# Attention values of two heads at a time in two row halves of a PSUM bank, with finer waits in front of the forgetting heads' values

## The edit

1. Forgetting heads: the values wait tile by tile of keys (order 0, 1, 3, 2) where they waited for all copies at once; they go to bank 1, for the last pair bank 2, where they went to bank 5. The wait for the previous pair's output moves behind the first transposes; ScalarE makes a panel's high part after the output copy and not before the turned copies.
2. Latent and local heads: values by pairs after each second head, V stationary (64 columns), turned probabilities moving (128 columns), head 0 of the pair to rows 0 to 63 and head 1 to rows 64 to 127 of bank 5. ScalarE copies the bank out to `yv`, four transposes (`back`) turn it to tokens after the next panel, and VectorE scales two heads. `prt` and `sinv` hold more heads, and squares of the group norm go to other tiles.
3. Five warming matmul calls at the start where there were three.

```diff
-            def fox_values(it, v):
+            def fox_values(it, v, b):
-                for e in range(2):
-                    pe.wait_ge(*fx_c[e].at(it, "E2"))
-                    pe.wait_ge(*fx_o[e].at(it, "E"))
-                for j in range(TT):
+                for j in (0, 1, 3, 2):
                     at, n = KEYS_AT[j], S - j * P
                     for e in range(2):
-                        last = pe.matmul(bank[5][HALVES[e], j * P:S], v_fox[:, j, v(e)], fpt[:, e, at:at + n],
-                                         start=j == 0, stop=j == TT - 1)
+                        if j == 0:
+                            pe.wait_ge(*fx_c[e].at(it, "E0"))
+                            pe.wait_ge(*fx_c[0].at(it, "E2"))
+                        elif j == 1:
+                            pe.wait_ge(*fx_o[e].at(it, "E"))
+                        elif j == 2:
+                            pe.wait_ge(*fx_c[e].at(it, "E2"))
+                        last = pe.matmul(bank[b][HALVES[e], j * P:S], v_fox[:, j, v(e)], fpt[:, e, at:at + n],
+                                         start=j == 0, stop=j == 2)
...
                     col_panel(bank[0][:], at)
-                    if not first:
-                        pe.wait_ge(*fx_l.at(it - 1, "YL"))
                     fox_transposes(it, 0)
                     fox_scores(it, 1)
                     if first:
                         pe.wait_ge(*ret_end.at(l * RH + RH - 1, "G1"))
+                    else:
+                        pe.wait_ge(*fx_l.at(it - 1, "YL"))
                     col_panel(bank[1][:], at + 1)
...
                     fox_transposes(it, 1)
-                    fox_values(it, v)
+                    if not last_pair:
+                        pe.wait_ge(*fx_q.at(it + 1, "K"))
+                    fox_values(it, v, VALUES[last_pair])
...
-            def mla_values(m, h):
-                it = m * MH + h
+            def mla_values(m, pair):
+
+                it = m * MH + 2 * pair + 1
                 pe.wait_ge(*mla_ev.at(it, "E2"))
                 pe.wait_ge(*mla_dve.at(it, "E"))
                 for qt in range(TT):
+                    q = slice(qt * P, (qt + 1) * P)
                     for j in range(qt + 1):
                         blk = FIRST_BLOCK[qt] + j
-                        last = pe.matmul(bank[5][:, HEAD_OUT + qt * M_V:HEAD_OUT + (qt + 1) * M_V],
-                                         prt[:, blk * P:(blk + 1) * P], vm[:, j, h * M_V:(h + 1) * M_V],
-                                         start=j == 0, stop=j == qt)
-                last.then_inc(mla_pe.sem, 1)
+                        for i in range(2):
+                            h = 2 * pair + i
+                            last = pe.matmul(bank[5][HALVES[i], q], vm[:, j, h * M_V:(h + 1) * M_V],
+                                             prt[:, i, blk * P:(blk + 1) * P], start=j == 0, stop=j == qt)
+                last.then_inc(mla_v.sem, 1)
+
+            def back(o, values, copied, pair):
+
+                pe.wait_ge(*copied.at(pair, "Y"))
+                for t in range(TT):
+                    last = pe.transpose(o[:, t * P:(t + 1) * P], yv[:, t * P:(t + 1) * P], ident)
+                last.then_inc(values.sem, 1)
...
                 for h in range(MH):
                     it = m * MH + h
+                    if h == 3:
+                        pe.wait_ge(*mla_o.at(m * 2, "O1"))
                     fill(m, h)
+                    if h == 2:
+                        bank_free(m, h + 1)
+                        back(bank[FILL_BANK[h + 1]], mla_v, mla_y, m * 2)
                     pe.wait_ge(*mla_ex.at(it, "X"))
-                    if h:
-                        pe.wait_ge(*mla_dve.at(it - 1, "O"))
+                    if h % 2:
+                        pe.wait_ge(*mla_ev.at(it - 1, "E2"))
+                        pe.wait_ge(*mla_dve.at(it - 1, "E"))
                     transposes(pr[:, h % 2, :], mla_pe.sem)
...
-                    mla_values(m, h)
+                    if h % 2:
+                        mla_values(m, h // 2)
...
-            for _ in range(3):
+            for _ in range(5):
                 pe.matmul(bank[7][:], rstd[:, 0:P], rstd[:], start=True, stop=True)
...
+                def values_copied(values, st, pair):
+                    act.wait_ge(*values.at(pair, "V"))
+                    act.activation(yv[:], bank[5][:], ACT.Copy).then_inc(st.sem, 1)
...
-            def normalised(dst, h, st):
-
-                dve.tensor_tensor(dst[:, :, h * SDH:(h + 1) * SDH],
-                                  bank[5][:, HEAD_OUT:HEAD_OUT + TT * SDH].rearrange("p (t c) -> p t c", c=SDH),
-                                  sinv[:, h % 2, :].rearrange("p (t c) -> p t c", c=1).to_broadcast([P, TT, SDH]),
-                                  ALU.mult).then_inc(st.sem, 1)
+            def normalised(dst, values, st, pair, o):
+
+                dve.wait_ge(*values.at(pair, "B"))
+                for i in range(2):
+                    h = pair % 2 * 2 + i
+                    dve.tensor_tensor(dst[:, :, h * SDH:(h + 1) * SDH],
+                                      o[:].rearrange("p (t c) -> p t c", c=P)[:, :, i * SDH:(i + 1) * SDH],
+                                      sinv[:, h, :].rearrange("p (t c) -> p t c", c=1).to_broadcast([P, TT, SDH]),
+                                      ALU.mult).then_inc(st.sem, 1)
```

More of the change, by code:

```diff
@@ L323, in build @@
         lsg = sb("lsg", [P, 2, 10 * P], F32, qkv_mem)
+        prt_mem = ExitStack()
+        prt = sb("prt", [P, 2, 10 * P], F32, prt_mem)
+        prt_mem.close()
         spl_mem = ExitStack()
-        prt = sb("prt", [P, 10 * P], F32, spl_mem)
+        gap("spl", 10 * P * 4, spl_mem)
         spl = sb("spl", [P, 10 * P], F32, spl_mem)
@@ L329, in build @@
         spo = sb("spo", [P, 10 * P], F32R, qkv_mem)
-        pr = lsg
+        pr, yv = lsg, ssq
         smx = sb("smx", [P, 2, TT], F32, qkv_mem)
@@ L333, in build @@
         ssum = sb("ssum", [P, 2, TT], F32, qkv_mem)
-        sinv = sb("sinv", [P, 2, TT], F32, qkv_mem)
+        sinv = sb("sinv", [P, 4, TT], F32, qkv_mem)
         esk = sb("esk", [P, 2, TT], F32, qkv_mem)
@@ L440, in build @@
         mla_ex = Steps(sem("mla_exp_act"), "X")
-        mla_pe = Steps(sem("mla_values_pe"), "T0", "T1", "T2", "V")
-        mla_dve = Steps(sem("mla_values_dve"), "E", "R", "O")
-        mla_ev = Steps(sem("mla_values_act"), "E0", "E2")
+        mla_pe = Steps(sem("mla_turned_probs_pe"), "T0", "T1", "T2")
+        mla_v = Steps(sem("mla_values_pe"), "V", "B")
+        mla_y = Steps(sem("mla_values_act"), "Y")
+        mla_o = Steps(sem("mla_out_dve"), "O0", "O1")
+        mla_dve = Steps(sem("mla_values_dve"), "E", "R")
+        mla_ev = Steps(sem("mla_turned_probs_act"), "E0", "E2")
         swa_hi = Steps(sem("swa_operands_act"), "K", "Q0", "Q1")
@@ L450, in build @@
         swa_ex = Steps(sem("swa_exp_act"), "X", "K")
-        swa_pe = Steps(sem("swa_values_pe"), "T0", "T1", "V")
-        swa_dve = Steps(sem("swa_values_dve"), "E", "Q", "R", "O")
-        swa_ev = Steps(sem("swa_values_act"), "E0")
+        swa_pe = Steps(sem("swa_turned_probs_pe"), "T0", "T1")
+        swa_v = Steps(sem("swa_values_pe"), "V", "B")
+        swa_y = Steps(sem("swa_values_act"), "Y")
+        swa_o = Steps(sem("swa_out_dve"), "O0", "O1")
+        swa_dve = Steps(sem("swa_values_dve"), "E", "Q", "R")
+        swa_ev = Steps(sem("swa_turned_probs_act"), "E0")
         sb_sc = Steps(sem("stick_scores_pe"), "Z")
@@ L490, in build @@
         KEYS_AT = (0, 512, 1024, 896)
+        VALUES = (1, 2)
         HEAD_OUT = 2 * P
@@ L893, in swa_turn, with swa_values @@
                     last.then_inc(swa_pe.sem, 1)
-            def swa_values(m, h):
-                it = m * SWH + h
+            def swa_values(m, pair):
+                it = m * SWH + 2 * pair + 1
                 pe.wait_ge(*swa_ev.at(it, "E0"))
@@ L899, in swa_values @@
                 for qt in range(TT):
+                    q = slice(qt * P, (qt + 1) * P)
                     for j in range(max(qt - 1, 0), qt + 1):
                         blk = 2 * qt + j - qt + 1
[L902 to L906, removed]
+                        for i in range(2):
+                            last = pe.matmul(bank[5][HALVES[i], q], vtm[:, j, SDH * pair:SDH * (pair + 1)],
+                                             prt[:, i, blk * P:(blk + 1) * P], start=j == max(qt - 1, 0), stop=j == qt)
+                last.then_inc(swa_v.sem, 1)
             def stick_scores(m, h):
@@ L948, in stick_values, with bank_free @@
                 last.then_inc(sb_pe.sem, 1)
-            def fill(m, c):
+            def bank_free(m, c):
                 it = m * 2
@@ L958, in fill @@
                 pe.wait_ge(*free[c])
+            def fill(m, c):
+                bank_free(m, c)
                 col_panel(bank[FILL_BANK[c]][:], At(0, SECOND + m * LAYER2 + BT_CONV + c))
@@ L1077, in hybrid @@
```

(94 more changed lines are left out.)

## The computation

```python
def forgetting_attention(q, k, v, log_f):        # 8 heads of 64
    ...
        p = jax.nn.softmax(logits, axis=-1)
        return jnp.einsum('bhqk,bhkd->bhqd', p.astype(v.dtype), v)
def causal_softmax_attention(q, k, v):           # latent heads: 4 of 64
    ...
        p = jax.nn.softmax(sc, axis=-1)
        return jnp.einsum('bhqk,bkhd->bqhd', p, vf)
def swa_sink_attention(q, k, v, sinks):          # local heads: 4 of 64, window 128, keys of one and the tile before
    ...
    probs = jax.nn.softmax(jnp.concatenate([scores, sink], axis=-1), axis=-1)[..., :-1]
    out = jnp.einsum('bnhgqk,bnkhd->bnqhgd', probs, vv)
```

## Where the time went without the edit

| | before |
| --- | --- |
| time, median of 3 runs | 2823.67 us (2823.51 to 2823.70) |
| the profiled execution, its own time | 2823.37 us |
| its span | 2821.4 us |
| TensorE matmuls busy | 2801.6 us (99%), 13156 instructions |
| TensorE weight loads busy | 2316.1 us (82%) |
| VectorE busy | 1476.5 us (52%) |
| ScalarE busy | 1042.1 us (37%) |
| chain that ended last | PE 94%, DVE 2%, ACT 2%, DMA 1%, issue 1% |
| granted TensorE clock, mean of the span | 0.999 |

### Profiler output for the unedited kernel

The page is one execution under the profiler, slowest core; times in us unless marked ns, Lnnn a source line. Parts: engine busy times, 40 slices in busy tenths (PEclk is TensorE's granted clock), DMA queues, the critical chain, the costliest instruction groups (busy, mean ns, idle before and its releaser), DMA issues.

```text
span 2821.4 us, 35474 instructions
## 1 busy us (share of the span) xinstructions
PE 2801.6 (99%) x13156; PEld 2316.1 (82%) x13156; DVE 1476.5 (52%) x2176; ACT 1042.1 (37%) x1646; POOL 0.2 (0%) x4
## 2 busy tenths in 40 slices
PE   9999999999999999999999999999999999999998
PEld 7888888878888888888888887888888888888887
DVE  5445255675554425444344567554442565666565
ACT  4232124364232322232223345332222344754474
POOL 0000000000000000000000000000000000000000
PEclk9999999999999999999999999999999999999999
DMA  4322232212222232223223221222323221122112
GB/s 150 104 89 99 88 127 89 73 55 91 96 97 96 97 104 87 99 89 104 97 87 121 82 68 62 97 96 97 100 93 104 97 90 45 46 97 91 55 50 82
DMA packets 69503, 253.38 MB, mean 90 GB/s; under 512 B 7712, under 2 KB 7840, under 8 KB 69152
## 3 DMA queue, kind: packets, MB, share of 16 engines
q1 hardware_dynamic: 67824, 245.41, 25.6%
q10 hardware_dynamic: 1584, 6.64, 0.7%
HBM read 249.92 MB, written 2.10 MB: 89 GB/s over the span
## 4 chain that ended last, share of the span: by engine, by line
PE 94%; DVE 2%; ACT 2%; issue 1%; DMA 1%; ACTq 0%; SPq 0%; DVEq 0%
PE bank L553 26%; PE bank L555 26%; PE bank L554 26%; PE bank L666 1%; PE bank L668 1%; PE bank L667 1%; PE bank L934 1%; PE bank L1138 1%; PE bank L747 1%; PE bank L845 1%; DMA raw<-stream 1%; PE bank L945 1%; PE bank L857 1%; PE bank L1140 1%; PE bank L1139 1%
## 5 line engine op out<-in xcount | busy, mean ns | idle before, releaser
L553 PE MATMUL bank<-xh,wh 128*128 128x512 f32 x2368 | 932.3, 394 | 2.8 <-DVE start_l L2517 2.8
L555 PE MATMUL bank<-xh,wl 128*128 128x512 f32 x2368 | 922.8, 390 | 0.0
L554 PE MATMUL bank<-xl,wh 128*128 128x512 f32 x2368 | 922.1, 389 | 0.0
L1767 DVE TENSOR_TENSOR wl<-raw,wh 128x1024 fp32r<-128x1024 f32 x460 | 560.4, 1222 | 305.4 <-ACT wh L1253 302.4
L1253 ACT ACTIVATE wh<-raw 128x1024 fp32r<-128x1024 f32 x460 | 482.7, 1051 | 377.5 <-PE bank L555 224.3
L553 PEld LDWEIGHTS bank<-xh,wh 128*128 128x128 f32 x2368 | 445.2, 188 | 95.8 <-DVE start_d L2516 3.6
L555 PEld LDWEIGHTS bank<-xh,wl 128*128 128x128 f32 x2368 | 444.8, 188 | 93.2
L554 PEld LDWEIGHTS bank<-xl,wh 128*128 128x128 f32 x2368 | 445.3, 188 | 91.8 <-issue 1.7
L1278 ACT ACTIVATE sa<-ta 128x512 f32<-128x512 f32 x88 | 55.7, 632 | 637.7 <-DVE ta L1807 637.7
L1807 DVE TENSOR_TENSOR ta<-bank,rstd 128x512 f32<-128x512 f32 x88 | 60.8, 691 | 436.0 <-PE bank L555 435.9
L553 PE MATMUL bank<-uh,wh 128*128 (+1 forms) x704 | 274.0, 389 | 0.4 <-DVE wl L1767 0.4
(11 more groups left out here) (422 smaller groups left out, 2880.3 us busy)
## 6 DMA issues: line engine op xcount, KB each, us to landing
raw<-stream SPq DMA_DIRECT2D x460, 512.0 KB, 3.3
dec<-decay ACTq DMA_DIRECT2D x2, 1024.0 KB, 6.4
out<-x SPq DMA_DIRECT2D x3, 512.0 KB, 2.6
x<-x_t ACTq DMA_DIRECT2D x2, 512.0 KB, 6.3
x<-x_t SPq DMA_DIRECT2D x2, 512.0 KB, 8.2
rp<-rope ACTq DMA_DIRECT2D x2, 512.0 KB, 7.8
g_post<-rows ACTq DMA_DIRECT2D x2, 512.0 KB, 3.6
ffraw<-ff_w ACTq DMA_DIRECT2D x2, 428.0 KB, 10.2
```

Of the source, the lines that this page charges most:

```text
L553: pe.matmul(o, wh[:, s, c], rhs_h, start=first, stop=False)
L554: pe.matmul(o, wh[:, s, c], rhs_l, start=False, stop=False)
L555: return pe.matmul(o, wl[:, s, c], rhs_h, start=False, stop=last)
L1767: dve.tensor_tensor(wl[:, at.slot, :], raw[:, at.raw, :], wh[:, at.slot, :].bitcast(F32), ALU.subtract).then_inc(split_lo, 1)
```

## Timing with the edit

Change in run time: -0.38%.

| | before | after |
| --- | --- | --- |
| time, median of 6 runs each | 2823.46 us (2822.20 to 2823.70) | 2812.31 us (2812.06 to 2813.64) |
| ratio, 95% interval | | 0.9962 (0.9952 to 0.9972) |
| the profiled execution, its own time | 2823.37 us | 2813.64 us |
| its span | 2821.4 us | 2811.9 us |
| TensorE matmuls busy | 2801.6 us | 2794.4 us |

The change takes 11.1 us off, 0.4%. The profiled execution after is the slowest of its six, so its span is 9.5 us shorter, not 11.1.

The account below looks back on a forecast made before the run. TensorE was taken to bound the kernel, its matmuls busy 2801.6 of 2821.4 us. The terms -5.5 - 6 + 1 - 1.2 summed to about 12 us less, 2812 us, range 2806 to 2818 us.

Parts of the forecast that it names:

- Forgetting heads, forecast 5.5 us less: Before the values of all eight pairs TensorE stood 6.7 us for the last copies; 5.5 us were expected back.
- The step that the first key tile's 512 columns cover the wait for the last copies: Forgetting heads' values: the first key tile needs only the earlier copies, its 512 columns cover the rest of 6.7 us.
- one new wait, for the key load on bank 1: Forgetting heads' values: a new wait for the key load may keep some of the 5.5 us; no separate size.
- Latent and local heads, forecast 6 us less net: Values by pairs: 10 us less at the value instructions, 4 us more for turning back, net 6 us less.
- the time of a value instruction: Latent and local values: estimated 85 ns without tails, so 272 instructions cost 23 us where they cost 33.3.
- the old pace: Latent and local values before: about 121 and 125 ns an instruction, said to be set by the 128-column weight load.
- The way back: Latent and local heads: turning back costs 32 transposes at 126 ns, 4 us more.
- The copy out: Latent and local heads: copy out and scaling hide behind the next panel, as ScalarE and VectorE have room.
- The new waits: Latent and local heads: an allowance of 1 us, given beside the copy out and scaling.
- Start, forecast 1.2 us less: Before the first panel: two more warming calls fill the 2.8 us gap and keep TensorE at pace, 1.2 us less.
- The strongest way to end slower: Latent and local values: halves don't overlap, 7 us more, plus some 2 us waits in eight pairs; 2840 us; slower 0.04.
- The 134 ns: Value instruction without overlap of the row halves: a quarter of the 537 ns of unpaired 512-column latent score instructions.

## Looking back

### Why the prediction came out right in its total, and where its steps missed

The time forecast was 2812 us, the measured one 2812.31 us. That it came so close is luck: the total hides two misses that cancelled, 5.5 us from the forgetting heads that never came and some 5 us from the latent and local heads that were not forecast. The main cause of the measured 11.1 us is that the values of two latent or local heads run on TensorE at the same time.

**The main cause: two heads' values overlap on TensorE.** Before, each value instruction loaded 128 columns of turned probabilities as weights and moved 64 columns of V, one every 112 ns. The change loads V (64 columns) and moves the probabilities, with two heads alternating between the two row halves of the output bank. The same 272 instructions went from 33.3 to 16.6 us of busy time. With this part alone the kernel took 2815.42 us, 8.3 us less than before, and its hybrid layers gave 10.1 us in the trace. With the same instructions issued head after head, so that neighbours write the same half, they took 28.4 us and the kernel 2824.67 us: the whole gain was gone. The trace tells why. Within one head the instructions start every 109 ns in either order, so swapping the operands by itself took only 3 ns off the 112; what it does is to leave the other half of the columns free. The rest of the gain is that the other head's instructions run beside them in the alternating order, 40 in the 2.40 us that 20 took before. (By busy time head after head shows 104 ns an instruction against 121 before; most of that comes from 40 instructions sharing one tail and from the two heads' overlap where they meet, not from the swap.) The Trainium skill names the pair of steps in "TensorEngine Tiling (Array Packing)", section Performance Considerations: swap the stationary and streaming operands and tile the columns twofold when the streamed side has 64 columns. The Trainium skill's same page, section Overview, gives up to twice the rate for that. The runs agree, with 33.3 us against 16.6, and add that the order of issue decides whether the factor is had.

**Forgetting heads, forecast 5.5 us less: missed; they gave nothing.** The step that the first key tile's 512 columns cover the wait for the last copies held: of the 6.7 us of waits before the values 0.4 were left, and each pair's next panel started some 0.75 us earlier. What failed was the assumption that TensorE then keeps the lead. The next pair's maxima, exponentials, scaling and transposes form a chain through VectorE and ScalarE that was only just hidden behind the panel, and TensorE came to its end too early: 5.4 us of waits stood before the transposes instead. VectorE made both low parts of the next weight tiles (1.2 us each) before the maxima, as in the kernel before, where nobody waited for it, and the change had moved ScalarE's high part, which the second one needs, later still. With that second low part put behind the maxima the waits went without replacement and the kernel took 2805.39 us, 6.9 us less; with the high part alone moved back it took 2810.65 us. The forecast named one new wait, for the key load on bank 1; the trace shows 0.4 us at most in all before the values, and the one that mattered stood in a part of the stage that the forecast never looked at.

**Latent and local heads, forecast 6 us less net: right in mechanism, mis-sized.** The term was the time of a value instruction, set to 85 ns from the forgetting heads' 128-column instructions, which show 103 ns with their tails. It measured 60 to 62 ns, so the values gave 16.7 us of busy time and not 10. The row that the 85 ns came from would have told: 3.3 us in eight groups of four is 0.41 us a group, of which 0.27 us is the length of the last instruction, so an estimate from it is 46 ns for each of the three steps between starts. The tail was most of the 103 ns, and only 18 were taken off. The forecast also put the old pace down to the 128-column weight load alone; with that load halved and no overlap the step is still 109 ns. The way back cost 4.8 us and not 4: four transposes by themselves take 150 ns each, since a short group bears its own tail, where ten in a row took 126. The copy out (0.6 us on ScalarE) and the scaling did hide behind the next panel: no wait for either stands in TensorE's list. The new waits, allowed for with 1 us, were 0.8 us, at the transposes of x, where the removed values used to hide ScalarE's copy. The profiled execution lost 1.7 us more to a granted clock of 0.51 over 3.4 us. 16.7 - 4.8 - 0.8 - 1.7 leaves 9.4 us, and the panels show 8.5. Busy time counts each group's last instruction whole, although the next group starts during it: from the first start of each group to the start of what follows, the values fell from 30.3 to 16.1 us and the way back took 3.7, which leaves 8.0; the other 0.5 us are not assigned. Without the stretch at half clock these heads give about 10.2 us: 10.1 in the trace of the pairs alone, 10.3 in that with the low part put behind the maxima.

**Start, forecast 1.2 us less: right.** It gave 1.4 us in the trace. Five warming calls alone took the kernel from 2823.91 to 2821.85 us, with an interval of the ratio that just takes in 1, and put its trace 1.7 us ahead at the end. The gap before the first panel shrank from 2.8 to 0.4 us, and the granted clock was 1.00 between 9.1 and 12.2 us, where it was 0.50 before and six matmuls ran at 0.43 us from start to start and not 0.23.

**The strongest way to end slower** was that the halves don't overlap at 128 columns. It was worth naming: the kernel with head after head is nearly that case, and there the gain is gone. The 134 ns given for it was too high against 109 from start to start, and the buffer waits beside it never came.

So the forecast sum, -5.5 for the forgetting heads, -6 + 1 for the latent and local heads with new waits and -1.2 for the start, should have read 0, -8.5 and -1.4 for the profiled execution, and 0, -10.2 and -1.4 for one without the stretch at half clock.

### What to carry to other kernels

Where a matmul moves 64 columns or fewer over a 128-column weight load, swap the operands, pair the work of two heads in the two row halves of a bank, and issue the two alternately; then count turning the result back, by the busy time of such short groups. When a wait on the busiest engine is removed, follow the chain of the other engines around the loop once more: the question is how much slack the next meeting point had, and whether work that nobody waits for yet (here a low part of a weight tile that is used panels later) stands ahead of work that the busiest engine needs next. Work taken out between two dependent groups also takes away the cover that it gave them.

### What the runs showed of the hardware

- f32 matmul instructions of 64 loaded and 128 moving columns start every 109 ns within one row half of a bank, whether the other half is used or not. Alternating between the halves runs two such streams at once: 40 instructions in 2.40 us, against 4.20 us head after head. With 128 columns loaded the step is 112 ns, for 64 moving columns (the latent heads before) and for 128 (the retention values) alike. The records of the weight loads (137 ns, against 192 ns for 128 columns) are the same in either order and don't show the difference.
- The granted clock fell to half for 3.4 us at the same place of the first hybrid layer in two of five traces of kernels with the same 0.8 us wait there, and near the end in one trace behind a wait of 1.9 us. What decides it is not shown. The six executions of the changed kernel fall in two groups, 2812.1 to 2812.3 us (four) and 2813.4 to 2813.6 us (two); the profiled one with the half-clock stretch is in the upper group. For the other one this is a guess, as it left no trace; its mean granted clock is on record as 0.97, that of the other five as 0.999 or 1.0, but its time is only 1.1 us longer than the median, and an estimate from 3% of the span would be some 80 us, so that figure doesn't settle it.
- With three warming calls the length of the slow start differs between two traces: in that of before the pace changed at 12.2 us, in that of the pairs alone at 14.5 us. In both TensorE had stood idle for some 3 us (2.8 and 3.1) before the first panel; with five calls it stood 0.4 us and the clock did not fall.
